# Mixer tail of a hybrid RWKV-7 / Hyena step on one core: weight tiles split in halves, end of the group norm on GpSimd, last projection tile moved into the first convolution

## What was changed

1. `make_hi` and `make_lo` work in two halves of a tile with a count after each, so that VectorE can begin its subtraction when the first half is rounded. TensorE still waits for the whole tile.
2. VectorE keeps the reciprocal of the group norm; the other seven instructions go to GpSimd (`gating`). The bonus has a buffer of its own, TMP2 lies elsewhere.
3. The transposes of z come ahead of the filters' transforms. Input tile 21 is computed in two pieces inside the first convolution: one between the forward and the inverse transforms, one behind the inverse transforms. ScalarE and VectorE split the tile after next, and ScalarE copies tile 21 out, behind the first convolution's own work.
4. The high and low parts of the gated result (YAH, YAL) are made in the second convolution, ahead of the low part of the Hyena result.

```diff
@@ -178,8 +178,7 @@
                   ("filter", l, 0), rest[1][0], ("filter", l, 1), ("gn", l, 2), rest[1][1],
-                  ("filter", l, 2), ("gn", l, 3), ("filter", l, 3), rest[2][0], ("gn", l, 4), rest[2][1],
-                  ("turn_z", l)]
+                  ("turn_z", l), ("filter", l, 2), ("gn", l, 3), ("filter", l, 3)]
         sched += [("conv", l, 0), ("conv", l, 1)]
@@ -195,6 +194,8 @@
             tiles.append(("ada" if what == "ada" else "in", a[0], a[1], 0))
+        elif what == "conv" and a[1] == 0:
+            tiles.append(("in", a[0], 21, 0))
         elif what == "merge":
@@ -349,10 +350,11 @@
         TMP = at(19968, "TMP", [P, 4, TOK])
-        TMP2 = at(20992, "TMP2", [P, 4, TOK])
+        TMP2 = at(22016, "TMP2", [P, 4, TOK])
         TMP3 = at(18944, "TMP3", [P, 4, TOK])
...
         YAL = at(23040, "YAL", [P, 4, TOK], F32R)
+        BONUS = at(4096, "BONUS", [P, 4, TOK])
         GATE = at(23040, "GATE", [P, 4, TOK])
@@ -598,6 +600,21 @@
+            def gating(l):
+
+                pool.wait_ge(ev("gn_rstd"), l + 1)
+                pool.wait_ge(ev("bonus_read"), l + 1)
+                pool.wait_ge(ev("gate_copied"), l + 1)
+                steps(pool.tensor_tensor(YT[:, :, :], YT[:, :, :], TMP2[:, :, :], ALU.mult))
+                steps.wait()
+                for b in range(4):
+                    gw, gb = ROW_AT["gw"] + b, ROW_AT["gb"] + b
+                    steps(pool.tensor_scalar(YT[:, b, :], YT[:, b, :], PT[:, gw:gw + 1], PT[:, gb:gb + 1], ALU.mult, ALU.add))
+                steps.wait()
+                steps(pool.tensor_tensor(YT[:, :, :], YT[:, :, :], BONUS[:, :, :], ALU.add))
+                steps.wait()
+                pool.tensor_tensor(YT[:, :, :], YT[:, :, :], GATE[:, :, :], ALU.mult).then_inc(ev("ya"), 1)
+
             for l in range(LAYERS):
@@ -621,6 +638,7 @@
                 pool.dma_start(F3[:, :, :], A["hy_f3"][l].rearrange("k (o n) -> k o n", n=DR)).then_inc(f3_in, 16)
+                gating(l)
                 for w in range(2):
@@ -931,7 +949,7 @@
-                pe.wait_ge(act_read, read_no[number["in", l, 21, 0]])
+                pe.wait_ge(act_read, read_no[number["in", l, 20, 0]])
                 turn_z(l, 0)
@@ -939,8 +957,14 @@
                         pe.wait_ge(ev("gated"), 2 * l + g + 1)
+                    own = bank_of[number["in", l, 21, 0]]
+                    bank = own if o and g else 1 - own
+                    if g and not o:
+                        pe.wait_ge(ev("zT"), 4 * l + 1)
+                    elif g:
+                        pe.wait_ge(act_read, read_no[number["in", l, 21, 0]])
                     for b in range(4):
-                        last = pe.transpose(PS[:, g, b * P:(b + 1) * P], HY[:, b, g * T:(g + 1) * T], IDENT[:, :])
+                        last = pe.transpose(PS[:, bank, b * P:(b + 1) * P], HY[:, b, g * T:(g + 1) * T], IDENT[:, :])
                     last.then_inc(ev("zT_ps"), 1)
@@ -954,6 +978,8 @@
                     mm(PS[:, 5 + 2 * g, :], DFT[:, 3, :], ZT[:, g, :], start=True, stop=True).then_inc(ev("zF"), 1)
+                if o == 0:
+                    product(number["in", l, 21, 0], HTH, HTL, 0, 2)
                 for g in range(G):
@@ -961,6 +987,8 @@
                     last.then_inc(ev("conv_ps"), 1)
+                if o == 0:
+                    product(number["in", l, 21, 0], HTH, HTL, 1, 2)
@@ -1103,7 +1131,8 @@
                 k, w = tile_width(n)
-                fn(WH[:, m % 2, 0:k * w], WRING[:, n % RING, 0:k * w], ACT.Copy).then_inc(hi_ready, 4)
+                for c in (slice(0, k * w // 2), slice(k * w // 2, k * w)):
+                    fn(WH[:, m % 2, c], WRING[:, n % RING, c], ACT.Copy).then_inc(hi_ready, 2)
@@ -1257,9 +1286,6 @@
                     fn(TMP2[:, :, :], TMP2[:, :, :], ACT.Sqrt).then_inc(ev("gn_root"), 1)
-                elif part == 4:
-                    act.wait_ge(ev("ya"), l + 1)
-                    fn(YAH[:, :, :], YT[:, :, :], ACT.Copy).then_inc(ev("ya_hi"), 1)
@@ -1280,12 +1306,18 @@
                     act.wait_ge(ev("zT_ps"), 2 * (2 * l + o) + g + 1)
-                    fn(ZT[:, g, :], PS[:, g, :], ACT.Copy).then_inc(ev("zT"), 1)
+                    own = bank_of[number["in", l, 21, 0]]
+                    bank = own if o and g else 1 - own
+                    fn(ZT[:, g, :], PS[:, bank, :], ACT.Copy).then_inc(ev("zT"), 1)
...
                 if o == 0:
+                    make_hi(number["in", l, 21, 0] + 2)
+                    mix(l, 21)
                     copy_z(l, 1)
                 else:
+                    act.wait_ge(ev("ya"), l + 1)
+                    fn(YAH[:, :, :], YT[:, :, :], ACT.Copy).then_inc(ev("ya_hi"), 1)
                     for g in range(G):
@@ -1382,10 +1414,10 @@
                 m = split_no[n]
-                dve.wait_ge(hi_ready, 4 * m + 4)
                 k, w = tile_width(n)
-                tt(WL[:, m % 2, 0:k * w], WRING[:, n % RING, 0:k * w], WH[:, m % 2, 0:k * w].bitcast(F32), ALU.subtract)\
-                    .then_inc(lo_ready, 4)
+                for x, c in enumerate((slice(0, k * w // 2), slice(k * w // 2, k * w))):
+                    dve.wait_ge(hi_ready, 4 * m + 2 * x + 2)
+                    tt(WL[:, m % 2, c], WRING[:, n % RING, c], WH[:, m % 2, c].bitcast(F32), ALU.subtract).then_inc(lo_ready, 2)
@@ -1642,25 +1674,11 @@
                     dve.wait_ge(ev("gn_bonus"), l + 1)
-                    tt(two(TMP[:, :, :]), PS[:, 6:8, :], two(RW[:, 8:12, :]), ALU.mult).then_inc(ev("bonus_read"), 1)
+                    steps.wait()
+                    tt(two(BONUS[:, :, :]), PS[:, 6:8, :], two(RW[:, 8:12, :]), ALU.mult).then_inc(ev("bonus_read"), 1)
                 elif part == 3:
                     dve.wait_ge(ev("gn_root"), l + 1)
-                    steps(dve.reciprocal(TMP2[:, :, :], TMP2[:, :, :]))
-                    steps.wait()
-                    steps(tt(YT[:, :, :], YT[:, :, :], TMP2[:, :, :], ALU.mult))
-                    steps.wait()
-                    for b in range(4):
-                        steps(ts(YT[:, b, :], YT[:, b, :], param("gw", b), param("gb", b), ALU.mult, ALU.add))
-                    steps.wait()
-                    dve.wait_ge(ev("bonus_read"), l + 1)
-                    steps(tt(YT[:, :, :], YT[:, :, :], TMP[:, :, :], ALU.add))
-                    steps.wait()
-                    dve.wait_ge(ev("gate_copied"), l + 1)
-                    tt(YT[:, :, :], YT[:, :, :], GATE[:, :, :], ALU.mult).then_inc(ev("ya"), 1)
-                else:
-                    dve.wait_ge(ev("ya"), l + 1)
-                    dve.wait_ge(ev("ya_hi"), l + 1)
-                    tt(YAL[:, :, :], YT[:, :, :], YAH[:, :, :].bitcast(F32), ALU.subtract).then_inc(ev("ya_lo"), 1)
+                    dve.reciprocal(TMP2[:, :, :], TMP2[:, :, :]).then_inc(ev("gn_rstd"), 1)
@@ -1699,10 +1717,6 @@
                 stt(b, b, 2.0, f, ALU.mult, ALU.subtract).then_inc(ev("filt"), 1)
-
-            def first_turn(l):
-                dve.wait_ge(ev("filt"), 2 * l + 2)
-                dve.wait_ge(ev("ya_lo"), l + 1)
@@ -1728,6 +1742,13 @@
                     steps.wait_for(mark, 2 * l + g + 1)
+                if o == 0:
+                    make_lo(number["in", l, 21, 0] + 2)
+                if o:
+                    dve.wait_ge(ev("ya"), l + 1)
+                    dve.wait_ge(ev("ya_hi"), l + 1)
+                    tt(YAL[:, :, :], YT[:, :, :], YAH[:, :, :].bitcast(F32), ALU.subtract).then_inc(ev("ya_lo"), 1)
+                    dve.wait_ge(ev("ya_lo"), l + 1)
                 for g in range(G if o else 0):
@@ -1890,12 +1911,12 @@
                     make_lo(number["ada", a[0], a[1], 0] + 2)
-                elif what in ("cond", "o", "part", "ada", "turn", "z", "line"):
+                elif what in ("cond", "o", "turn_z", "part", "ada", "turn", "z", "line"):
                     pass
...
                      "values": values, "ht": ht, "ht_done": ht_done, "wprep": wprep, "scan": scan,
-                     "gn": gn, "sine": sine, "filter": filt, "turn_z": first_turn, "conv": conv, "merge": merge, "gates": gates,
+                     "gn": gn, "sine": sine, "filter": filt, "conv": conv, "merge": merge, "gates": gates,
                      "resid": resid, "affine": affine, "router": router,
```

## What the kernel has to compute

```python
def _rwkv7(p, lp, s0):                      # ... scans give ys, ks
    y_n = ((y32 - mean) * lax.rsqrt(var + GN_EPS)).reshape(B, L, D_RWKV)
    y_n = y_n * lp['rwkv_gn_w'] + lp['rwkv_gn_b']
    bonus = jnp.sum(r_h * (0.5 * (ks[0] + ks[1])) * lp['rwkv_r_k'], -1, keepdims=True) * v_h
    y = (y_n + bonus.reshape(B, L, D_RWKV)) * (jax.nn.sigmoid(g_low) @ lp['rwkv_g2'])

def _hyena(p, lp):
    z, *gates = jnp.split(short_conv(p), 3, axis=-1)
    kf = _hyena_filters(L, lp, p.dtype)
    for n in range(2):
        zf = jnp.fft.rfft(z, n=2 * L, axis=1)
        conv = jnp.fft.irfft(zf * kf[None, :, n], n=2 * L, axis=1)[:, :L]
        z = gates[n] * (conv + lp['hy_skip'][n] * z)

def _mixer(h, lp, s0):
    proj = h @ lp['w_in']                   # rwkv part, hyena part, g_a, g_b
    y_a, s_fin = _rwkv7(p_r, lp, s0); y_b = _hyena(p_h, lp)
    merged = sigmoid(g_a) * (y_a @ lp['w_pa']) + sigmoid(g_b) * (y_b @ lp['w_pb'])
    return merged @ lp['w_o'], s_fin
```

## Where the time went without the edit

| | before |
|---|---|
| median of 3 runs (lowest to highest) | 2289.76 us (2287.56 to 2289.79) |
| profiled execution: time / span | 2289.57 us / 2287.8 us |
| TensorE busy | 2015.5 us (88%) |
| VectorE busy | 1135.6 us (50%) |
| ScalarE busy | 759.8 us (33%) |
| GpSimd busy | 106.6 us (5%) |
| chain that ended last | PE 78%, DVE 12%, ACT 4%, issue 4%, DMA 1% |

### Its profile

The page is one execution under the profiler, slowest core; times in us unless marked ns, Lnnn a source line. Parts: engine busy times, 40 slices in busy tenths (PEclk is TensorE's granted clock), DMA queues, the critical chain, the costliest instruction groups (busy, mean ns, idle before and its releaser), DMA issues.

```text
span 2287.8 us, 30938 instructions
## 1 busy us (share of the span) xinstructions
PE 2015.5 (88%) x13189; PEld 1709.5 (75%) x13189; DVE 1135.6 (50%) x1458; ACT 759.8 (33%) x924; POOL 106.6 (5%) x161
## 2 busy tenths in 40 slices
PE   6789998898779997788988878789999999999996
PEld 2766666665669986666765657788988989899895
DVE  1635444336665546544444475544545545455454
ACT  1332222324134433322223332343433434343342
POOL 3011000000020000101001000000000000000000
PEclk9869989899989998779898999799999999999998
DMA  9403323324155553221232322246555555555552
GB/s 288 132 27 112 112 75 112 112 84 124 55 161 186 185 200 93 69 74 57 93 94 93 97 88 86 98 129 194 185 175 174 168 193 173 186 168 183 186 164 83
DMA packets 247417, 301.27 MB, mean 132 GB/s; under 512 B 8427, under 2 KB 224080, under 8 KB 247152
## 3 DMA queue, kind: packets, MB, share of 16 engines
q1 hardware_dynamic: 240112, 286.28, 39.1%
q0 software_dynamic: 4192, 11.28, 1.6%
q10 hardware_dynamic: 2976, 1.73, 0.3%
HBM read 297.69 MB, written 1.57 MB: 131 GB/s over the span
## 4 chain that ended last, share of the span: by engine, by line
PE 78%; DVE 12%; ACT 4%; issue 4%; DMA 1%; ACTq 0%; DVEq 0%; SPq 0%
PE PS L665 13%; PE PS L666 12%; PE PS L667 12%; PE PS L708 6%; PE PS L995 5%; PE PS L996 5%; PE PS L997 5%; PE PS L833 2%; ACT WH L1106 2%; PE PS L830 2%; PE PS L783 2%; DVE WL L1387 2%; PE PS L851 1%; DVE WL L1396 1%; DMA WRING<-in_w_ada 1%
## 5 line engine op out<-in xcount | busy, mean ns | idle before, releaser
L665 PE MATMUL PS<-HTH,WH 128*128 128x256 f32 x2448 | 725.1, 296 | 81.2 <-DVE WL L1396 38.0
L1387 DVE TENSOR_TENSOR WL<-WRING,WH 128x2048 fp32r<-128x2048 f32 (+1 forms) x213 | 460.2, 2162 | 533.2 <-ACT WH L1106 530.8
L666 PE MATMUL PS<-HTL,WH 128*128 128x256 f32 x2448 | 707.2, 289 | 0.0
L667 PE MATMUL PS<-HTH,WL 128*128 128x256 f32 x2448 | 706.5, 289 | 0.0
L1106 ACT ACTIVATE WH<-WRING 128x2048 fp32r<-128x2048 f32 (+1 forms) x213 | 385.9, 1812 | 691.6 <-PE PS L667 443.8
L665 PEld LDWEIGHTS PS<-HTH,WH 128*128 128x128 f32 x2448 | 481.3, 197 | 103.8 <-issue 65.2
L666 PEld LDWEIGHTS PS<-HTL,WH 128*128 128x128 f32 x2448 | 482.2, 197 | 1.2 <-issue 0.5
L667 PEld LDWEIGHTS PS<-HTH,WL 128*128 128x128 f32 x2448 | 481.7, 197 | 0.0
L708 PE MATMUL PS<-WRING,CONDT 128*2 128x256 f32 x768 | 197.7, 391 | 5.7 <-DMA WRING<-in_w_ada 4.6
L995 PE MATMUL PS<-WH,AH 128*128 128x512 f32 x440 | 171.8, 391 | 13.9 <-DVE WL L1387 13.9
L996 PE MATMUL PS<-WH,AL 128*128 128x512 f32 x440 | 171.3, 389 | 0.0
(11 more groups left out here) (319 smaller groups left out, 2179.3 us busy)
## 6 DMA issues: line engine op xcount, KB each, us to landing
WRING<-in_exp_w_in SPq DMA_DIRECT2D x80, 1024.0 KB, 5.4
WRING<-in_w_ada SPq DMA_DIRECT2D x48, 1024.0 KB, 5.2
WRING<-in_w_in SPq DMA_DIRECT2D x42, 1024.0 KB, 5.4
WRING<-in_exp_w_out SPq DMA_DIRECT2D x40, 1024.0 KB, 5.0
WRING<-in_ffn_w_in SPq DMA_DIRECT2D x22, 1024.0 KB, 5.1
WRING<-in_ffn_w_out SPq DMA_DIRECT2D x11, 1024.0 KB, 4.9
WRING<-in_w_o SPq DMA_DIRECT2D x8, 1024.0 KB, 5.0
WRING<-in_exp_w_in SPq DMA_DIRECT2D x16, 512.0 KB, 3.8
```

What stands on the lines that cost most here:

```text
L665: mm(out, h[:, kb, c], hi[:, kb, :], start=kb == 0, stop=False)
L666: mm(out, h[:, kb, c], lo[:, kb, :], start=False, stop=False)
L667: last = mm(out, s[:, kb, c], hi[:, kb, :], start=False, stop=kb == k - 1)
L1387: tt(WL[:, m % 2, 0:k * w], WRING[:, n % RING, 0:k * w], WH[:, m % 2, 0:k * w].bitcast(F32), ALU.subtract)\
```

## Timing with the edit

The kernel now needs 1.7% less time.

The changed kernel takes 2249.51 us (median of 6 runs, 2244.17 to 2260.49) against 2289.44 us before (6 runs, 2287.12 to 2291.47): ratio 0.9834, 95% interval 0.9808 to 0.9861. The runs of the changed kernel spread over 16 us, those of the kernel before over 4 us.

The account below looks back on a forecast made before the run. Most of the kernel was taken as bound by TensorE, each layer's mixer tail as a serial chain. Mixer tails 18.4 plus halved splits 9 gave 27.4 us, 2289.8 to about 2263 us, range 2254 to 2277.

Parts of the forecast that it names:

- the halves' term: Weight splits: subtraction starts about 0.9 us sooner wherever TensorE waits for a fresh tile; 19 such or likely waits, 9 us.
- elsewhere TensorE is full and nothing changes: Outside the mixer tails and the waits for fresh tiles: TensorE is already full, so no gain is counted.
- The reordered mixer tail: Mixer tail of each layer: work that does not feed the spectrum leaves the path; 9.2 us a layer, 18.4 us for both.
- First spectrum: First convolution, mixer tail: its spectrum can start about 1.1 us behind the reciprocal, 12.4 us earlier.
- End of the group norm on GpSimd: Mixer tail: gating on GpSimd costs about 12 us, wanted only behind the second gating, so it should stay hidden.
- Given back in front of the second spectrum: Between first gating and second spectrum: tile 21's second half, rounding of the tile after next and copies cost 2 us.
- The low part of the gated result in front of the merge: End of the mixer tail: this work moves in front of the merge and gives back about 1.2 us.
- The rival named in the forecast: GpSimd and VectorE contention loses 9 us a layer, extra split instructions delay feed-forward work some 10 us; about 2300 us; slower 0.04.

## Looking back

### Why it got faster by more than forecast

**Main cause of the measured outcome: the halved splits.** With nothing but the halves (rounding and subtraction of a weight tile each in two instructions) put into the kernel before, it took 2256.7 us against 2288.15 us (ratio 0.9862, 0.9823 to 0.99): 31.5 us, where the whole change gave 34.2 us on the same chip and 40 us in the first measurement. With the halves alone taken out of the changed kernel it took 2287.22 us (ratio to the kernel before 0.9988, 0.9977 to 0.9999).

**How it works.** TensorE waits for a tile's high and low part. Where one of an expert's two products ends and the next begins, TensorE wants a tile whose buffer only just came free, and there the rounding and the subtraction run one after the other in front of it. Timelines of ScalarE, VectorE and TensorE at one such wait of TensorE (start us, us, instruction, in brackets the idle time before it and what ended it). The kernel before:

```profile
1646.46 1.92 ACT L1106 ACTIVATE WH<-WRING 128x2048 fp32r<-128x2048 f32 x1 [1.25 <-PE PS L667]
```

```profile
1648.49 2.29 DVE L1387 TENSOR_TENSOR WL<-WRING,WH 128x2048 fp32r<-128x2048 f32 x1 [1.87 <-ACT WH L1106]
```

```profile
1650.93 0.47 PE L995 MATMUL PS<-WH,AH 128*128 128x512 f32 x1 [1.74 <-DVE WL L1387]
```

The kernel after:

```profile
1622.94 2.01 ACT L1135 ACTIVATE WH<-WRING 128x1024 fp32r<-128x1024 f32 x2 [1.16 <-PE PS L685]
```

```profile
1624.11 2.36 DVE L1420 TENSOR_TENSOR WL<-WRING,WH 128x1024 fp32r<-128x1024 f32 x2 [1.22 <-ACT WH L1135]
```

```profile
1626.62 0.47 PE L1023 MATMUL PS<-WH,AH 128*128 128x512 f32 x1 [0.96 <-DVE WL L1420]
```

The subtraction starts 2.03 us behind the rounding's start before and 1.17 us after. The pair is done in 4.32 and 3.53 us (1648.49 + 2.29 - 1646.46; 1624.11 + 2.36 - 1622.94). TensorE's wait falls from 1.74 to 0.96 us there.

**The step that failed: the size of the halves' term.** The forecast had the mechanism right, a subtraction that starts 0.9 us sooner at a fresh tile (measured 0.86, and a wait 0.8 us shorter), but allowed 9 us for the whole span and said that elsewhere TensorE is full and nothing changes. The halves measured 31.5 us. Three things were left out:

- It valued 19 waits at half a microsecond. In the expert part alone the time in which TensorE did not work, most of it at such tiles, fell from 34.0 to 21.4 us with the halves alone, 12.6 us.
- The matmuls got cheaper too. Before, the granted clock fell to its lower level, 1.2 of 2.4 GHz, three times in the middle of the expert part, each time behind a wait of TensorE of 1.81 us. In windows of 10 us around the falls (length, busy us and count of PE, PEld, DVE, ACT, POOL, mean granted clock, DMA share, GB/s) the kernel before shows:

```profile
1778.50:1788.50 10.00, 8.76 (x61) 8.79 (x62) 3.43 (x2) 2.65 (x2) 0.00 (x0) 0.83 0.66 210
1973.00:1983.00 10.00, 8.86 (x62) 8.89 (x63) 3.33 (x2) 2.64 (x2) 0.00 (x0) 0.83 0.67 210
2167.50:2177.50 10.00, 8.96 (x63) 8.99 (x64) 3.23 (x2) 2.67 (x2) 0.00 (x0) 0.83 0.69 211
```

  With the halves alone the same three waits take 1.02 or 1.03 us, and none of these falls is left. A mean clock of 0.83 over 10 us is 1.7 us of full-speed work lost, 5.1 us for the three, as much as the matmuls of the expert part became shorter (767.83 to 762.73 us). With the halves alone taken out of the changed kernel the three falls are there again, each behind a wait of 1.81 us:

```profile
1774.50:1784.50 10.00, 9.26 (x65) 9.29 (x66) 2.94 (x2) 2.67 (x2) 0.00 (x0) 0.83 0.67 211
1969.00:1979.00 10.00, 9.32 (x66) 9.35 (x67) 2.87 (x2) 2.67 (x2) 0.00 (x0) 0.83 0.68 210
2163.60:2173.60 10.00, 9.49 (x67) 9.52 (x68) 2.70 (x2) 2.66 (x3) 0.00 (x0) 0.83 0.66 211
```

  Three other waits of 1.81 us and one of 2.16 us in the kernel before brought no fall, so a wait of that length makes one possible, not certain. The Trainium skill's "TensorE: Matmul & The Clock Gate" (Part 1, The HAM clock gate) says that the throttled clock is the default and that activity lifts it. These rows fit it as far as they go: the clock fell behind a wait and rose again while the matmuls ran on.
- The split is on the chain in more places than TensorE's waits for it name. With the halves alone the projection of layer 0 fell from 65.2 to 60.0 us, the norm and projection of layer 1 from 79.6 to 74.6 us, and the stretches from merge to norm by 2.9 and 3.9 us: 17.0 us in all. Half of that, 8.5 us, is time in which TensorE did not work. Only 3.2 us of it stand in the list of waits under the split's own lines; the rest stands mostly under other operations of VectorE and ScalarE. One of them, RW, comes right behind a subtraction in VectorE's order: TensorE waited 2.3 us for it before and not at all with the halves. The other half is shorter matmuls, and not all of it is sure, as the clock goes: the norm and projection of layer 1 took 77.4 us in the changed kernel at a granted clock of 0.84, 74.6 us with the halves alone at 0.88. With the halves taken out of the changed kernel the four stretches took about 14 us more than with them.

These three add up to 34.7 us; the scans and mixer tails of the trace with the halves alone were 3.4 us longer than before.

**The reordered mixer tail gave 2.6 us in layer 0, not 9.2.** The tail runs from the first matmul of the Hyena filters to the first of the merge. Each of its two convolutions has a spectrum (VectorE's products and sums of the transforms with the filter) and, behind the inverse transforms, a gating. All its steps together, measured from the start of the tail (us):

```
                                 before  after  after, no two-input
                                                operations on GpSimd
first spectrum starts             49.9    36.8    36.9
first spectrum ends               57.4    47.8    44.4
first gating ends                 61.4    53.6    48.4
second spectrum starts            63.9    60.2    56.2
merge starts                      76.9    74.3    70.3
```

- First spectrum forecast 12.4 us earlier: right, 13.1 us.
- End of the group norm on GpSimd forecast to stay hidden: wrong. Its result was never waited for, but it held VectorE up. That cost 3.4 us in the spectrum, and TensorE, idle for 4.7 us meanwhile, ran the eight pairs of inverse transforms behind it at a granted clock of 0.50 (a pair every 0.43 us; before, at 1.00, every 0.22): 1.7 us more. With GpSimd's two-input operations left out both were gone, and the tail was 4.0 and 3.9 us shorter in the two layers. TensorE's first inverse transform in the kernel after, with its wait:

```profile
559.13 0.79 PE L987 MATMUL PS<-DFT,PAB 128*128 128x128 f32 x2 [4.74 <-DVE PAB L1733]
```

- Given back in front of the second spectrum, forecast 2 us: 4.2 us. ScalarE could begin rounding only when the second piece of input tile 21 was done, 1.55 us behind the end of the first gating (564.80, 566.35); then came the rounding (2.00 us) and the copy of tile 21 (0.55 us).
- The low part of the gated result in front of the merge, forecast 1.2 us: 1.0 us.

So the two errors went opposite ways: the two mixer tails gave about 5 us in the traces instead of 18.4, and the halves 31.5 us instead of 9. That they cancelled in part is luck: the error on the halves alone is 22.5 us, and the time came out 13.5 us below the forecast.

**The rival named in the forecast** (GpSimd and VectorE slow each other, and twice as many split instructions delay other work, about 2300 us) was half right. The first part is real, 4 us a layer where it had 9. The second isn't seen: the dense feed-forward part took 187.6 us before and 187.4 us with the halves alone.

**What stays open.** The scans differ by up to 10 us between traces of the same kernel (387.1 and 397.0 us in layer 0), which is why the small terms can be read in the traces and not in the times. The kernels with halves also spread more from run to run (11 to 21 us over 4 to 6 runs each, against 6 us over 10 runs with the halves alone taken out of the change and 11 us over 13 runs of the kernel before). The time goes with the mean granted clock: of four runs of the changed kernel side by side, two took 2244.47 and 2244.78 us at 0.927 and 0.926, two 2263.18 and 2265.36 us at 0.918 and 0.919. What sets the clock of a run was not tried.

### To carry to other kernels

Where two engines prepare a tile one after the other and a third waits for both, cut the tile so that they overlap: the gain is the overlap at every wait for a fresh tile, and the clock that TensorE keeps when its waits are shorter. Count such places along the chain, not only in the list of waits under the split's own line. An operation moved to an engine off the path isn't free if the engine on the path is held up while it runs. Before work goes to GpSimd, look for VectorE operations with two inputs in SBUF in the same stretch, and for such holds in the trace at hand.

### What the hardware showed that was not expected

- A VectorE operation with both inputs in SBUF (128x512, 0.69 us alone) that began while GpSimd ran a two-input operation took 1.98 or 2.82 us and ended about 0.55 us behind it: GpSimd's ended at 555.79 and 558.53 us, VectorE's at 556.34 and 559.08. So it was a hold until GpSimd's operation had ended. VectorE operations with one input in PSUM took 0.68 or 0.69 us under the first of GpSimd's two-input operations. The Trainium skill's "GPSIMD Engine Reference" (1. Specifications) says that GpSimd shares its SBUF interfaces with VectorE, with contention for VectorE instructions with two SBUF inputs. The trace agrees.
- It also went the other way round. Two VectorE operations with two inputs in SBUF followed each other from 550.61 to 551.93 us in 0.71 and 0.68 us, and the second of GpSimd's four scalings, which have one tensor input in SBUF each and took 0.56 us otherwise, began among them at 550.78 us, took 1.49 us and ended 0.34 us behind them. So a GpSimd operation with one input takes part as well, and in these rows the engine that was already at it went through. GpSimd's scalings (count, then ns: least, median, most) in the kernel after, and with its two-input operations left out, where they met no such operation of VectorE:

```profile
L612 POOL TENSOR_SCALAR YT<-YT,PT x8: 555/556/1494, 550.2 to 1338.3; 128x256 f32<-128x256 f32 x8
```

```profile
L610 POOL TENSOR_SCALAR YT<-YT,PT x8: 548/550/552, 558.5 to 1342.1; 128x256 f32<-128x256 f32 x8
```

- The trace of the kernel before already shows the hold, in the scans. VectorE's operation with two inputs in SBUF that began just ahead of GpSimd's took 0.42 us, the next one of the same shape 0.95 us, and it ended 0.28 us behind GpSimd's (177.59, 177.31); all 16 of its kind took 0.86 us or more. VectorE, then GpSimd:

```profile
176.29 0.42 DVE L1553 SCALAR_TENSOR_TENSOR T<-AA,KK 128x256 f32<-128x256 f32 x1 [2.23 <-ACT EI L1229]
176.64 0.95 DVE L1554 SCALAR_TENSOR_TENSOR AR<-KK,EX 128x256 f32<-128x256 f32 x1
```

```profile
176.45 0.86 POOL L581 TENSOR_TENSOR T<-T,RW 128x256 f32<-128x256 f32 x1
```

- A fall of the granted clock followed three of six waits of TensorE of 1.81 us in the expert part of the kernel before, and none of the waits of 0.95 to 1.30 us at the same places in the kernels with halves.
